# A decoder block on eight cores: gates and queries moved, attention values a block later, other load orders, softplus by halves, eleven row buffers

## What was changed

Nothing of what is computed changes, but for the order and form of some sums. These are its parts.

- **Loads.** c and the first modulation chunk stand ahead of the constants. The fourth modulation chunk goes to `ada_room` in three pieces, without a ring wait. The indexer query comes in two halves, all three query chunks stand ahead of x, and the small projection's weights ahead of the second half of x. Three gate chunks stand ahead of the value chunk and one behind it. The last expert query chunk has room of its own (`last_query`).
- **Modulation.** TensorE takes row blocks 0 and 1, VectorE the last five, and ScalarE the first product of chunks 1 to 3. TensorE's direct products run a chunk ahead. The angles are computed after the first chunk. The indexer query starts as each own block is ready.
- **Norms.** The inverse root is exp(-log/2) on ScalarE. The halves of x are scaled by one fused operation on VectorE and shifted by ScalarE; GpSimd takes no part.
- **Pieces.** They are issued after the second half's root. The sum order is 3, 3, 2 ahead of the search, four within it (eight rounds each), and four behind the mask.
- **Gates and values.** Three gate chunks are made ahead of the values, the first scores and softplus after four value tiles, and the fourth gate chunk in block 0.
- **Loop.** The fixed mask is added with the scores, so VectorE's edge product falls away. Softplus runs for one half after the other. Each sparse head's steps are re-ordered, with `sa_turn(n)` in block n and the values for two heads together a block or two later, with three `probT` buffers. The sparse query is turned by products with the identity, into both partition halves, and the logits' halves use one partition half each.
- **Tail.** One modulation sum stands ahead of the last values. Two products with no use (`IDLE_PRODUCTS`) stand ahead of h2's transposes. `scores` makes the query in its turned form. The queries of heads 6 and 7 are made after head 0 (`last_queries`), and gather 8 waits for them.
- **Routing.** For head 0 the first eight experts come from an 8 by 8 grid of the first eight of both halves, ahead of the rest.
- **Gathers.** Eleven buffers. The dot product writes over the row it read.

The diff, cut to its core:

```diff
-ROWBUFS = 10
+ROWBUFS = 11
...
+SCORES_AT = 4
...
-C_ADA, C_QIX, C_QSB, C_QSA, C_SMALL, C_KSB, C_VSB, C_GATE, C_UP, C_OUT, C_QUERY = 0, 4, 5, 6, 7, 8, 9, 10, 14, 16, 18
...
+C_ADA, C_QIX, C_QSB, C_QSA, C_SMALL, C_KSB, C_GATE, C_VSB, C_LAST_GATE, C_UP, C_OUT, C_QUERY = 0, 3, 4, 5, 6, 7, 8, 11, 12, 13, 15, 17
...
+IDLE_PRODUCTS = 2
+ADA_PE = 2
+ADA_LAST = ((0, 4, "ada_rows0_in"), (4, 6, "ada_rows4_in"), (6, 8, "ada_rows6_in"))
...
+            sp.dma_start(cT, I["c"]).then_inc(sem("c_in"), 16)
+            chunk(C_ADA, I["w_ada_cols"][0])
+            sp.dma_start(consts_sb[:, :], I["consts"]).then_inc(sem("consts_in"), 16)
+            sp.dma_start(own_tokens, I["own"]).then_inc(sem("own_in"), 16)
+            for dst, name in ((b_cols, "b_cols"), (g_col, "g_col"), (pos_i, "pos")):
+                sp.dma_start(dst[:, :], I[name]).then_inc(sem("setup_in"), 16)
+            for n in range(1, ADA_RING):
                 chunk(C_ADA + n, I["w_ada_cols"][n])
-            chunk(C_QIX, I["w_qix"])
+            for first, end, name in ADA_LAST:
+                rows_of = slice(first * HALF, end * HALF)
+                sp.dma_start(ada_room[:, rows_of], I["w_ada_cols"][ADA_RING][:, rows_of]).then_inc(sem(name), 16)
...
+            for part in range(2):
+                rows_of = slice(part * CHUNK // 2, (part + 1) * CHUNK // 2)
+                sp.dma_start(ring[C_QIX % RING][:, rows_of], I["w_qix"][:, rows_of]).then_inc(
+                    sem(f"ring_in{C_QIX % RING}" if part else "qix_rows0_in"), 16)
             chunk(C_QSB, I["w_qsb"])
             chunk(C_QSA, I["w_qsa"])
+            tokens(0)
+            chunk(C_SMALL, I["w_small"])
             tokens(1)
-            chunk(C_SMALL, I["w_small"])
...
+            for n in range(3):
+                chunk(C_GATE + n, I["w_gate"][n])
...
+            chunk(C_LAST_GATE, I["w_gate"][3])
...
+            chunk(C_QUERY, I["w_query"][0])
+            sp.wait_ge(sem("sa_done"), NT // 2)
+            sp.dma_start(last_query, I["w_query"][3]).then_inc(sem("last_query_in"), 16)
+            for n in range(1, 3):
                 chunk(C_QUERY + n, I["w_query"][n])
...
+            for g, dst in ((0, 3), (1, 1)):
+                for i in range(HB):
+                    h = HB * g + i
+                    for u in range(2):
+                        last = pe.matmul(bank(dst)[u * HD:(u + 1) * HD, i * P:(i + 1) * P],
+                                            q_raw["sa"][:, h * HD:(h + 1) * HD], ident, start=True, stop=True)
+                last.then_inc(sem("qsaT_done"), 1)
+            for n in range(3):
+                if n == 1:
+                    pe.wait_ge(sem("qT_ready"), 3)
+                own(C_GATE + n, n, "gate_done")
...
+                if t == SCORES_AT:
+                    pe.wait_ge(sem("gate_kept"), 2)
+                    sb_scores(0)
...
+            def sa_values(pair):
...
+                    for u in range(2):
+                        last = pe.matmul(ps[u * HD:(u + 1) * HD, 3, pair * P:(pair + 1) * P],
+                                         v_sa[:, s, pair // 2 * HD:(pair // 2 + 1) * HD], probT[(2 * pair + u) % 3][:, s * P:(s + 1) * P],
+                                         start=(s == 0), stop=(s == NT - 1), skip_group_check=True)
...
             for n in range(NT):
                 sb_sums(n, 0)
                 sb_sums(n, 1)
-                if n == 0:
-                    own(C_GATE + 3, 3, "gate_done", 0, KC // 2)
-                    pe.wait_ge(sem("gate_kept"), 1)
+                if n:
+                    sa_turn(n)
                 else:
-                    sa_turn(n - 1)
-                sb_values(n)
+                    own(C_LAST_GATE, 3, "gate_done", 0, KC // 2)
                 if n + 1 < NT:
                     sb_scores(n + 1)
-                if n + 1 < NT:
-                    sa_logits(n + 1)
+                sb_values(n)
                 if n == 0:
-                    own(C_GATE + 3, 3, "gate_done", KC // 2, KC)
-                if n == 1:
-                    pe.wait_ge(sem("gate_kept"), 2)
-                if n:
-                    sa_values(n - 1)
-            sa_turn(NT - 1)
-            sa_values(NT - 1)
-
-
+                    sa_logits(1)
+                    sa_turn(0)
+                    own(C_LAST_GATE, 3, "gate_done", KC // 2, KC)
+                if n + 2 < NT:
+                    sa_logits(n + 2)
+                if n >= 2 and n % 2 == 0:
...
+            for _ in range(IDLE_PRODUCTS):
+                pe.matmul(bank(7), ident, consts_sb[:, 0:HALF], start=True, stop=True)
...
+                    for r in range(2 * HPC):
+                        for k in range(KC):
+                            if c == 0 and r == 0 and k % 4 == 0:
+                                pe.wait_ge(sem("h2T_ready"), k // 4 + 1)
+                            last = pe.matmul(ps[:, 4, r * P:(r + 1) * P], w[:, k, at + r * P:at + (r + 1) * P], h2T[:, k, :],
+                                             start=(k == 0), stop=(k == KC - 1))
...
+            scores(0)
+            last_queries()
+            for c in range(1, SCORES_FIRST):
                 scores(c)
...
+            def inverse_root(dst, squares, rest):
+
+                order(act.activation(dst, squares, ACT.Ln, bias=rest, scale=1.0 / D))
+                return act.activation(dst, dst, ACT.Exp, scale=-0.5)
...
+            def shift(half):
+                for k in range(KC):
+                    act.wait_ge(sem("hx_ready"), half * KC + k + 1)
+                    act.activation(of_half(half, k), of_half(half, k), ACT.Identity,
+                                   bias=ada_t[:, k:k + 1]).then_inc(sem("h_ready"), 1)
...
+            def softplus(n):
+                cols = slice(0, HB * nq(n)[0])
                 for hb in range(2):
                     act.wait_ge(sem(f"z_done{hb}"), n + 1)
                     if n:
                         act.wait_ge(sem(f"m_done{hb}"), n)
-                    order.mark(act.activation(soft[hb][:, cols], ps[:, hb, cols], ACT.Abs))
-                for hb in range(2):
-                    order.wait(1)
-                    order.mark(act.activation(soft[hb][:, cols], soft[hb][:, cols], ACT.Exp, scale=-1.0))
-                for hb in range(2):
-                    order.wait(1 - hb)
+                    order(act.activation(soft[hb][:, cols], ps[:, hb, cols], ACT.Abs))
+                    order(act.activation(soft[hb][:, cols], soft[hb][:, cols], ACT.Exp, scale=-1.0))
...
-                    if k not in POOL_H:
-                        order(dve.tensor_tensor(of_half(half, k), of_half(half, k), rstd[:, tokens], ALU.mult))
-                        dve.tensor_scalar(of_half(half, k), of_half(half, k), mul_cols[:, k:k + 1], ada_t[:, k:k + 1], ALU.mult,
-                                          ALU.add).then_inc(sem("h_dve"), 1)
+                    dve.scalar_tensor_tensor(of_half(half, k), of_half(half, k), mul_cols[:, k:k + 1], rstd[:, tokens],
+                                             ALU.mult, ALU.mult).then_inc(sem("hx_ready"), 1)
...
-            ada_pieces(7, 8)
-            for j in range(8, ADA_PIECES):
-                best(TOPK // 8 // 8)
+            ada_pieces(6, 8)
+            for j in range(8, SUM_EARLY):
+                best(TOPK // 8 // (SUM_EARLY - 8))
                 ada_pieces(j, j + 1)
             order(dve.tensor_scalar(work[:], work[:], TAKEN, NEG, ALU.not_equal, ALU.mult))
             order(dve.tensor_tensor(work[:], work[:], causal[:], ALU.add))
+            ada_pieces(SUM_EARLY, ADA_PIECES)
             part_of = lambda n: ada_row[:, n * D:(n + 1) * D]
 
...
+                best16(*lists, range(2))
+                if c == 0:
+                    best_pairs(PK // 2)
+                    pick_rows(c, 0, PK // 2, PK // 2)
+                best16(*lists, range(2, 5))
...
-                dve.tensor_tensor_reduce(prod[j % 2], rows[j % ROWBUFS][:, 0:D], h2, 1.0, 0.0, ALU.mult, ALU.add,
+                in_row = rows[j % ROWBUFS][:, 0:D]
+                dve.tensor_tensor_reduce(in_row, in_row, h2, 1.0, 0.0, ALU.mult, ALU.add,
...
+            pool.wait_ge(sem("cols_ready"), 1)
+            pool.wait_ge(sem("rstd_ready"), 3)
...
+                if j == ROWBUFS - 3:
+                    pool.wait_ge(sem("last_q_done"), 1)
```

651 lines of the change are left out of this document (346 added, 305 removed).

## What the kernel has to compute

```python
# one layer; x (1024, 1024), c (1024)
shift1, scale1, gate1, shift2, scale2, gate2 = split(silu(c) @ w_ada + b_ada, 6)
h = rmsnorm(x, g_pre_mix) * (1 + scale1) + shift1
# token mixing: h @ w_in, split into
#   (A) 8 stick-breaking heads of 64: z = q k^T / 8, strictly causal,
#       a = exp(log_sigmoid(z) + sum of log_sigmoid(-z) over the keys between), o = a v
#   (B) 8 sparse heads (2 key/value groups), partial rotary; an indexer (8 heads of 64) scores
#       relu(q_ix k_ix^T) weighted per head, and the 256 best causal keys take part in a softmax
y = (sigmoid(gate_sb) * (o_sb @ w_up_sb) + sigmoid(gate_sa) * (o_sa @ w_up_sa)) @ w_out
x = x + gate1 * rmsnorm(y, g_post_mix)
h = rmsnorm(x, g_pre_ffn) * (1 + scale2) + shift2
# expert layer (PEER), per token and per head (8 heads):
#   q = h @ w_query (two halves of 128); s = q_half . sub_keys (128 each); the 16 best of each half;
#   the 16 best of their 16 x 16 sums are experts; g = softmax of those sums
#   y += g * gelu(h . expert_in[e]) * expert_out[e]        # 128 experts per token
x = x + gate2 * rmsnorm(y, g_post_ffn)
```

## The kernel as it stood

| what | us |
|---|---|
| three runs: median (lowest, highest) | 872.11 (840.49, 874.16) |
| the profiled execution, and its span on the slowest core | 840.41, span 838.6 |
| spans of the eight cores in it | 831.1 to 838.6 |
| busy: PE, PE weight loads, DVE, ACT, POOL | 672.6, 339.3, 524.8, 164.1, 189.2 |
| small projection's first instruction to its end, with what lies between | 78.6 to 122.0 |
| gates in front of the loop, loop, to the last sparse values | 270.0 to 370.9 |
| first gather issued | 423.5 |
| data moved | 206.08 MB, of it 153.63 MB by GpSimd's queue |

### Its profile

The page is one execution under the profiler, slowest core; times in us unless marked ns, Lnnn a source line. Parts: engine busy times, 40 slices in busy tenths (PEclk is TensorE's granted clock), DMA queues, the critical chain, the costliest instruction groups (busy, mean ns, idle before and its releaser), DMA issues.

```text
span 838.6 us, 6360 instructions; the slowest of 8 cores (831.1 to 838.6 us)
## 1 busy us (share of the span) xinstructions
PE 672.6 (80%) x2052; PEld 339.3 (40%) x2052; DVE 524.8 (63%) x1089; ACT 164.1 (20%) x390; POOL 189.2 (23%) x175
## 2 busy tenths in 40 slices
PE   2897999999999999999827868677686767739565
PEld 2834664444444467664513333242333324213221
DVE  6766862899999124432558476584856758476444
ACT  2043211301001235541212011020200202010002
POOL 1021310000000002200041535425253342524420
PEclk9588888888889999999968998989899898989999
DMA  8999663113320960017499999999999999999993
GB/s 244 325 340 337 214 205 146 50 51 112 138 101 10 311 256 2 1 51 249 153 297 342 339 342 331 339 340 342 342 324 341 339 345 323 340 341 343 329 344 151
DMA packets 28403, 206.08 MB, mean 246 GB/s; under 512 B 3665, under 2 KB 3665, under 8 KB 6865
## 3 DMA queue, kind: packets, MB, share of 16 engines
q0 software_dynamic: 21312, 153.63, 54.0%
q1 hardware_dynamic: 7056, 52.04, 18.1%
q10 hardware_dynamic: 2, 0.02, 0.0%
HBM read 205.14 MB, written 0.52 MB: 245 GB/s over the span
## 4 chain that ended last, share of the span: by engine, by line
PE 52%; DMA 31%; DVE 10%; issue 3%; ACT 2%; POOL 1%; SPq 0%; DVEq 0%; ACTq 0%; POOLq 0%
DMA kv_room<-in_experts,eid 14%; PE ps L636 11%; PE ps L372 8%; PE ps L443 7%; DMA h_room<-in_experts,eid 7%; DMA ada_room<-in_experts,eid 5%; PE ps L398 5%; PE ps L338 5%; DMA ring<-in_w_ada_cols 3%; DMA ring<-in_w_small 2%; PE ps L564 2%; PE ps L583 2%; PE ps L518 2%; PE ps L501 1%; PE ps L420 1%
## 5 line engine op out<-in xcount | busy, mean ns | idle before, releaser
L636 PE MATMUL ps<-kv_room,h_room 128*128 128x512 f32 x256 | 126.9, 634 | 42.2 <-DVE h_room L1150 42.0
L636 PE MATMUL ps<-h_room 128*128 128x512 f32 x208 | 106.3, 648 | 57.8 <-DVE h_room L1150 57.7
L1158 DVE CUSTOM_DVE_ANT_0 sig<-kv_room,later 128x1024 f32<-128x1024 f32 x64 | 78.4, 1225 | 64.8 <-DMA kv_room<-in_experts,eid 64.6
L1158 DVE CUSTOM_DVE_ANT_0 sig<-h_room,later 128x1024 f32<-128x1024 f32 x52 | 63.7, 1224 | 61.8 <-DMA h_room<-in_experts,eid 61.7
L1227 POOL DMA_INDIRECT h_room<-in_experts,eid x52 | 62.1, 1195 | 154.6 <-PE ps L636 94.8
L636 PEld LDWEIGHTS ps<-kv_room,h_room 128*128 128x128 f32 x256 | 48.2, 200 | 119.8 <-DVE h_room L1150 73.3
L1227 POOL DMA_INDIRECT kv_room<-in_experts,eid x64 | 75.1, 1174 | 95.2 <-PE ps L636 90.9
L636 PEld LDWEIGHTS ps<-h_room 128*128 128x128 f32 x208 | 39.8, 204 | 121.0 <-DVE h_room L1150 83.6
L837 ACT ACTIVATE h_room<-h_room 128x1 f32<-128x1 f32 x128 | 26.0, 203 | 303.7 <-DVE h_room L1158 303.7
L372 PE MATMUL ps<-h_room,ring 128*128 128x512 f32 x128 | 67.8, 701 | 1.2 <-ACT kv_room L710 0.8
L443 PE MATMUL ps<-ring,h_room 128*128 128x512 f32 x128 | 61.9, 651 | 0.0
(11 more groups left out here) (206 smaller groups left out, 816.4 us busy)
## 6 DMA issues: line engine op xcount, KB each, us to landing
ada_room<-in_w_ada_rest POOLq DMA_DIRECT2D x16, 1024.0 KB, 6.2
ring<-in_w_gate SPq DMA_DIRECT2D x4, 2048.0 KB, 12.0
ring<-in_w_query SPq DMA_DIRECT2D x4, 2048.0 KB, 7.8
ring<-in_w_ada_cols SPq DMA_DIRECT2D x3, 2048.0 KB, 19.0
h_room<-in_xT SPq DMA_DIRECT2D x16, 256.0 KB, 18.5
ring<-in_w_up SPq DMA_DIRECT2D x2, 2048.0 KB, 12.6
ring<-in_w_out SPq DMA_DIRECT2D x2, 2048.0 KB, 8.0
ring<-in_w_ada_cols SPq DMA_DIRECT2D x2, 1024.0 KB, 11.0
```

Source lines behind the costliest of these rows:

```text
L636: last = pe.matmul(bank(half), diag[j % DIAGS], rows[j % ROWBUFS][:, D + half * HALF:D + (half + 1) * HALF], start=(j == 0), stop=(j == NP ...
L1158: dve.tensor_tensor_reduce(prod[j % 2], rows[j % ROWBUFS][:, 0:D], h2, 1.0, 0.0, ALU.mult, ALU.add, dots[:, j:j + 1]).then_inc(sem("dot_do ...
```

## Expected

TensorE bounds the kernel until about 423 us, then the gathers' bytes over rate. Front 8, middle 8.4, into the gathers 2.9 and gathers 3 sum to 22.3 off 840.4: 818 us; likeliest case 808 to 828 (0.58), range 807 to 851.

## Measured

Faster: a run takes 2.5% less time than it did.

The changed kernel takes 821.02 us, median of ten runs (819.78 to 821.89); the kernel before, run beside it ten times, 841.25 (839.88 to 874.16). The ratio is 0.9753, with a 95% interval of 0.9720 to 0.9786: 20.2 us less, where 22.3 were forecast from the profiled 840.4 (818). The eight cores go in four pairs (0 and 1, 2 and 3, and so on), and in the changed kernel's runs here a pair either has its clock near 0.81 from about 80 to 238 us or doesn't, which is worth 26 us, and since the slowest core sets the time, one such pair is enough for the longer time.

The account below looks back on a forecast made before the run.

Parts of the forecast that it names:

- front: Start of the kernel through the small projection: earlier columns, small weights and half's root, 9.3 us counted as 8 (3 to 11).
- middle: Attention loop: queries' turn, logits from two row groups, sparse values in pairs and smaller terms, 8.4 us gained (1 to 13).
- into the gathers: From the norm chain to the first gather: norm 1.4 us earlier, query net 0, smaller grid; 2.9 gained (2 to 3.5).
- gathers: Row gathers: query chunk loaded beforehand 2.5 us (0 to 6), eleventh buffer 0.5 (0 to 4), together 3.
- (a) the columns: Column modulation at the start: earlier loads bring columns near 37 to 38 instead of 41.2; 4 us taken (1 to 6).
- (b): Front: query products run on without a stop, index weights 3.6 us, to 68; small weights land near 64 instead of 73.
- (c): Front, the half's root by logarithm and exponential with fused operations: tile 0 ends near 73.4 instead of 83.5, 10 us.
- Modulation list: VectorE's modulation pieces ahead of the loop's first sum: 15 us of slack hides them; without it each costs 3.1.
- Gates only change place: Middle: four gates of 6.9 us before and after, so their new place was given no gain or loss.
- first rival: Middle: drain and latencies eat the gain, pairs don't overlap (10.9 us lost), turn costs 1.7 more; 831, chance 0.16.
- third rival: Gathers gain more: 3.07 us a row and the query's full 6, 9 instead of 3; 811, chance 0.08.
- second rival: Slower than the profiled execution: the 0.81 clock holds to the first gather, costing 33 us; 851, chance 0.11.

Follow-up runs that it names:

- second control: The changed kernel itself with no edit, run again on another chip as the mark for other edits: 819.35 us, one run of six 794.24.
- split experiment: Changed kernel with the second half's sum one tile later and the fourth modulation chunk's products split anew between TensorE and VectorE: 818.25 us.
- the gates behind the values: Changed kernel with three gate chunks moved behind the stick-breaking values: 811.26 us, 17 of its 20 core pairs without the 0.81 clock stretch.
- first control: The changed kernel itself with no edit, run again as the mark for other edits: 820.72 us, ratio 0.9811 to the kernel before.

## Review

### Why the prediction was right, and where its terms were off

**The bound and the sum.** Both halves behaved as read: what comes before the first gather counted fully, what runs inside the gathers only by its bytes. 22.3 were forecast, 20.2 measured, within the likeliest case's own range. The forecast started from the slowest core of one execution, which was late at the first gather by 4.1 us against the mean of its eight; on the mean core the change is worth 17.9 (18.2 ± 0.6 between the held pairs of both kernels on the second control's chip). So part of the agreement is luck. By terms, on the shown cores: front 8 forecast, 6.8 measured; middle 8.4 against 8.8; into the gathers 2.9 against 4.9; gathers 3 against 1.2 (mean of the cores). Between the two cores shown the last is a loss of 1.7, so 20.5 - 1.7, and 0.2 at the end, make the 19.0 between the two profiled executions; the medians differ by 20.2. Taken back one at a time, the small weights' place cost 5.5, the pairing 5.4, the logits 5.2 and the small grid 1.9, less the turn's 1.6: some 16.4 us of the change are shown by experiment, if the edits simply add. The norms and the columns were only read from the traces.

**Front, (a) the columns: mis-sized.** Forecast 4, measured 0.4: own blocks begin at 40.95 instead of 41.36. The query products start 1.5 earlier (41.59), as they now begin with the first own block; 39 was forecast. The term counted loads and named TensorE's 3.41 as a thing that "can push this later"; it is what happened. TensorE's four pieces of work on the last two chunks stand one behind the other, 28.19 to 40.3, while VectorE's last product was done at 36.71. The loads were no longer the limit. The split experiment shows that the other engine is next: with less work on TensorE the products begin no earlier.

**Front, (b) and (c): the mechanism held, one price did not.** The first tile starts 9.7 us earlier, though the columns gave next to nothing, since the small weights no longer wait (their product is at 65.74, behind the sum, with no DMA before it). The 20.11 us wait of the earlier trace rows is gone; TensorE itself had stood still for only 4.68 of them. What made up for the columns is a price: the index weights' products were taken at 3.6 and took 1.85. Windows of the kernel before, core 4, during these products, and of the one after, core 2:

```profile
74.00:78.00 4.00, 4.00 (x15) 3.36 (x16) 0.00 (x0) 0.00 (x0) 0.68 (x2) 0.50 0.98 365
```

```profile
65.74:67.60 1.86, 1.85 (x17) 1.75 (x15) 0.28 (x1) 1.63 (x3) 0.00 (x0) 1.00 1.08 357
```

Before, they ran at 0.50, the 1.2 GHz level, behind the stop for the weights, and after at 1.00, without a stop. The forecast carried the low clock's price over; the first tile near 68 came true (68.89) by two errors against each other. The kernel with these weights back in their place pays 5.5 us at the same clock. Of the 9.7, 2.9 were lost by the end of the projection: the half's sum and the wait of 1.50 before it, and the clock of 0.81 from 80 us on, where before it began at 84.

**Modulation list: the cover was real at one clock only.** See the gates behind the values. At 1.00 the list ends 1 us before it is needed. "Gates only change place", counted as nothing, failed as a step in that sense: with the gates elsewhere the same kernel takes 6 to 15 us more. That the number came out all the same is luck: their new place also spreads the loads.

**Middle.** The queries' turn 2.3 (2.1 forecast, 0.071 an instruction against 0.066), the logits 1.13 (1.2), the values of two heads 1.92 and 1.97 (2.1 in the sum), taken away 5.2 and 5.8 us. By the chain a head's logits went from 1.77 to 1.06 and a pair's values from 3.78 to 1.90, so turn, logits and values together are worth some 11.6 (an estimate from these rows), where the sum had 9.3; the last sparse values moved by 8.8 against the keys' end. The other terms thus cost near 3, not 0.9, and weren't separated: the sum of the middle is right in part by luck. The first rival, that drain and latencies eat the middle, falls. The Trainium skill (TensorEngine Tiling (Array Packing), Key Properties) lets different tiles run in parallel and has a change of mode drain the engine; the trace agrees with the first, 3.28 against 1.92 for the same 32 instructions, and the rows at a change of mode show no idle time that could be a drain; one hidden in the instructions' own times would not be seen, and no run isolates it.

**Into the gathers.** The norm gave 1.6 (1.4 forecast). The query products took 3.81 for 32 instructions where 5.8 was taken, from the key scores' 0.71 for 4 (32 of these are 5.7): too dear by half. Per instruction it is 0.18 in the group of four and 0.12 in that of 32, so the price of a short group does not carry over to a long one. The net gain of that step was 0.4, not 0. The grid gave 2.8. The queries of the last two heads took 7.31, not 12; nobody waited for them.

**Gathers.** The eleventh buffer is worth under 1 us, as costed. The query chunk was costed at 2.5, by halving a price that is 6.2 in full: right for a chunk that is half out before the first gather. In the kernel before it was issued 4.6 us ahead of the gather, so about 1.6 of its 2.1 MB needn't compete, which leaves 1.6 us (an estimate at 340 GB/s). The rest of the expected 3 isn't there; the third rival, 9 us, falls (its time by the prediction's own numbers is 812, not 811).

**The clock.** The second rival, 0.81 up to the first gather, did not come: on core 2 it is 0.84 at 230 to 240 and 1.00 at 250, as before, and none of the changed kernel's 88 pairs took over 820.1 us. But 0.81 came back after 250 on the first control's chip (the row at 366), a sign that the prediction had named as one of being wrong, and twelve pairs of the variants took 837 to 860 us at a mean clock below 0.89. The step "half of this gain lies in the stretch at clock 0.81", with its worry whether that stretch ends at a fixed time, missed the larger thing: the stretch itself comes or doesn't, pair by pair, and is worth 26 us. The limiter that the Trainium skill describes (TensorE: Matmul & The Clock Gate, Part 1) would hold a die while its load lasts. The 0.81 in these rows is its 13/16, yet on the chip of the result it takes pairs of cores and ends at 238 to 240 with TensorE 10.00 of 10.00 busy before and after, and on the first control's chip it comes and goes.
